# Fewer DMA ways for the last 68 streamed units of the 2-chunk cores, and fewer idle copies, in an 8-core hybrid encoder layer

## What was changed

The 2-chunk program's stream units from `K_MLP + 60` on (68 of them) are each fetched by three transfers, of rows 0 to 62, 63 to 125 and 126 to 127, in place of one of 128 rows. The semaphore counts are adapted (48 for such a unit in place of 16). A transfer of 128 rows is dealt out to 16 ways, 8 rows each; one of 63 rows to nine, 7 rows each. `STAY` goes from 108 to 33 copies in the 2-chunk program and from 38 to 20 in the 4-chunk program. The other programs fetch as before.

```diff
-STAY = {2: 108, 4: 38}
+STAY = {2: 33, 4: 20}
...
+FEW_WAYS = {2: K_MLP + 60}
+ROWS_OF_FEW = (slice(0, 63), slice(63, 126), slice(126, P))
...
-def ring_slots(early):
+def ring_slots(early, few_ways):
...
-        count[s] = count.get(s, 0) + 1
-        nth.append(count[s])
-    return slots, before, nth
+        count[s] = count.get(s, 0) + 16 * (1 if k < few_ways else len(ROWS_OF_FEW))
+        landed_at.append(count[s])
+    return slots, before, landed_at
...
-            RING_SLOT, RING_BEFORE, RING_NTH = EARLY_RING if TOKENS_FIRST else LATE_RING
+            few_ways = FEW_WAYS.get(NC, K_ALL)
+            RING_SLOT, RING_BEFORE, RING_LANDED = ring_slots(TOKENS_FIRST, few_ways)
...
-                    sp.dma_start(ring(k), w_stream[k]).then_inc(landed[RING_SLOT[k]], 16)
+                    if k < few_ways:
+                        sp.dma_start(ring(k), w_stream[k]).then_inc(landed[RING_SLOT[k]], 16)
+                    else:
+                        for rows_of in ROWS_OF_FEW:
+                            sp.dma_start(ring(k)[rows_of], w_stream[k][rows_of]).then_inc(landed[RING_SLOT[k]], 16)
...
-                    pe.wait_ge(landed[RING_SLOT[k]], 16 * RING_NTH[k])
+                    pe.wait_ge(landed[RING_SLOT[k]], RING_LANDED[k])
```

More of the change, by code:

```diff
@@ L128, in ring_slots @@
         del joins[K_B]
-    turn, slots, before, nth, last, count = [], [], [], [], {}, {}
+    turn, slots, before, landed_at, last, count = [], [], [], [], {}, {}
     for k in range(K_ALL):
@@ L141, in ring_slots @@
         last[s] = k
-        count[s] = count.get(s, 0) + 1
-        nth.append(count[s])
-    return slots, before, nth
-LATE_RING, EARLY_RING = ring_slots(False), ring_slots(True)
+        count[s] = count.get(s, 0) + 16 * (1 if k < few_ways else len(ROWS_OF_FEW))
+        landed_at.append(count[s])
+    return slots, before, landed_at
 K_EARLY_C = K_C + RING_B - 1
@@ L923, in previous_token @@
                 def previous_token(k):
-                    dve.wait_ge(landed[RING_SLOT[k]], 16 * RING_NTH[k])
+                    dve.wait_ge(landed[RING_SLOT[k]], RING_LANDED[k])
                     small = k < 4
```

## The computation

```python
h = h + jnp.concatenate([y_a, y_b, y_c], axis=-1) @ w_out[l]     # 2048 x 2048
xn = rms_norm(h, norm_x[l]); mn = rms_norm(mem, norm_mem[l])
q = xn @ x_wq[l]; k = mn @ x_wk[l]; v = mn @ x_wv[l]             # 2048 x 512 each
...
h = h + o @ x_wo[l]                                              # 512 x 2048
xn = rms_norm(h, norm_mlp[l])
h = h + jnp.square(jax.nn.relu(xn @ mlp_w1[l])) @ mlp_w2[l]      # 2048 x 8192, 8192 x 2048
return rms_norm(h, norm_final)
```

## The kernel as it stood

| | us |
|---|---|
| median of 3 runs | 988.26 (986.02 to 993.62) |
| the profiled execution, its own time | 990.19 |
| its span, slowest core (core 4, 8 chunks) | 988.5 |
| core 0 (8 chunks) | 986.2 |
| cores 1 and 5 (2 chunks) | 968.1 and 974.1 |
| cores 2 and 6 (6 chunks) | 934.8 and 937.0 |
| cores 3 and 7 (4 chunks) | 942.4 and 940.1 |

### One profiled run, no edit

How to read it: one execution, slowest core, us unless ns; L and a number is a source line. 1 busy time by engine, 2 the same in 40 slices (tenths; PEclk the granted TensorE clock), 3 DMA queues, 4 the chain that set the end, 5 groups by cost and what they waited for, 6 DMA issues and landing times.

```text
span 988.5 us, 23476 instructions; the slowest of 8 cores (934.8 to 988.5 us)
## 1 busy us (share of the span) xinstructions
PE 904.6 (92%) x10592; PEld 520.0 (53%) x10592; DVE 358.5 (36%) x734; ACT 218.9 (22%) x488; POOL 47.1 (5%) x104
## 2 busy tenths in 40 slices
PE   7899999999998989999999999999998777777774
PEld 6685558777776767777776534543332212212221
DVE  4577537666564656565654311011000000000001
ACT  5441103324343434342423311011000000000000
POOL 7630000000000000000000000000000000000000
PEclk9999999999999999999999999998999999999998
DMA  7668982111111111111318999999999999999994
GB/s 212 212 214 258 331 288 73 46 56 37 54 49 41 45 45 43 47 46 47 96 47 276 319 341 340 339 332 336 346 340 406 421 420 420 421 420 420 420 420 162
DMA packets 43756, 226.99 MB, mean 230 GB/s; under 512 B 5136, under 2 KB 6160, under 8 KB 20352
## 3 DMA queue, kind: packets, MB, share of 16 engines
q1 hardware_dynamic: 42368, 219.70, 62.1%
q0 software_dynamic: 1136, 5.68, 1.9%
q10 hardware_dynamic: 144, 0.03, 0.0%
HBM read 224.87 MB, written 0.52 MB: 228 GB/s over the span
## 4 chain that ended last, share of the span: by engine, by line
PE 70%; DMA 22%; POOL 3%; issue 2%; DVE 1%; ACT 0%; SPq 0%; POOLq 0%; DVEq 0%; ACTq 0%
PE ps L1335 11%; PE ps L1341 11%; DMA ring_c<-in_w_stream 9%; PE ps L1336 8%; PE ps L1337 8%; DMA ring_b<-in_w_stream 8%; PE ps L1744 6%; PE ps L1756 6%; DMA ring_a<-in_w_stream 5%; PE ps L1892 5%; PE ps L1612 2%; PE ps L1620 2%; PE ps L1420 1%; PE ps L1411 1%; PE ps L1402 1%
## 5 line engine op out<-in xcount | busy, mean ns | idle before, releaser
L1335 PE MATMUL ps<-act_hi,w_hi 128*128 128x512 f32 x336 | 149.2, 444 | 5.3 <-DVE w_lo L906 5.3
L1336 PE MATMUL ps<-act_lo,w_hi 128*128 128x512 f32 x336 | 133.2, 396 | 0.0
L1337 PE MATMUL ps<-act_hi,w_lo 128*128 128x512 f32 x336 | 132.9, 396 | 0.0
L1322 DVE TENSOR_TENSOR relu_ff<-relu_ff 128x512 f32<-128x512 f32 x8 | 5.5, 692 | 249.5 <-ACT relu_ff L888 249.5
L661 ACT ACTIVATE w_hi<-w_raw 128x512 fp32r<-128x512 f32 (+1 forms) x104 | 63.1, 610 | 111.6 <-PE ps L1337 110.1
L906 DVE TENSOR_TENSOR w_lo<-w_raw,w_hi 128x512 fp32r<-128x512 f32 (+1 forms) x104 | 71.0, 688 | 26.0 <-ACT w_hi L661 25.7
L1335 PEld LDWEIGHTS ps<-act_hi,w_hi 128*128 128x128 f32 x336 | 63.5, 189 | 29.6 <-issue 7.6
L1337 PEld LDWEIGHTS ps<-act_hi,w_lo 128*128 128x128 f32 x336 | 63.9, 190 | 14.8
L1336 PEld LDWEIGHTS ps<-act_lo,w_hi 128*128 128x128 f32 x336 | 64.1, 191 | 8.4 <-issue 0.2
L1744 PE MATMUL ps<-ring_b,ff_turned 128*64 128x512 f32 x208 | 49.8, 604 | 12.7 <-DMA ring_b<-in_w_stream 10.0
L661 ACT ACTIVATE ff_turned<-ps 128x512 f32<-128x512 f32 x8 | 4.8, 597 | 251.2 <-PE ps L1345 251.2
(11 more groups left out here) (339 smaller groups left out, 1308.5 us busy)
## 6 DMA issues: line engine op xcount, KB each, us to landing
ring_b<-in_w_stream SPq DMA_DIRECT2D x70, 1024.0 KB, 26.4
ring_c<-in_w_stream SPq DMA_DIRECT2D x61, 1024.0 KB, 26.7
ring_a<-in_w_stream SPq DMA_DIRECT2D x49, 1024.0 KB, 11.9
w_raw<-in_w_split SPq DMA_DIRECT2D x96, 256.0 KB, 3.5
x_t<-in_x_turned SPq DMA_DIRECT2D x8, 512.0 KB, 6.9
ring_a<-in_mem_turned POOLq DMA_DIRECT2D x1, 2048.0 KB, 9.0
w_raw<-in_w_lora SPq DMA_DIRECT2D x8, 128.0 KB, 5.7
ring_a<-in_a_bias POOLq DMA_DIRECT2D x1, 1024.0 KB, 5.5
```

Source lines behind the costliest of these rows:

```text
L1335: mm(dst, a_hi, b_hi, start=start, stop=False)
L1336: mm(dst, a_hi, b_lo, start=False, stop=False)
L1337: return mm(dst, a_lo, b_hi, start=False, stop=stop)
```

## Expected

The 8-chunk cores' stream was taken to set the end: 4 to 5 us before 682 us, plus 11 us to 746 us, less 3 us, sum 12 to 13 us faster. Forecast 976 us, range 967 to 987.

## On the chip

The edit cost 2.8% of the run time.

| | before | after |
|---|---|---|
| median, us | 987.14 (985.64 to 993.62, 4 runs) | 1017.88 (1011.09 to 1023.34, 4 runs) |
| ratio, 95% interval | | 1.0276 (1.0195 to 1.0357) |
| the profiled execution, its own time | 990.19 | 1023.34 |
| slowest core's span | 988.5 (core 4) | 1021.5 (core 1) |

A forecast was written before the change was run, and what follows sets the result against it.

The forecast's parts named there:

- The 8-chunk cores are bound by their stream, and the neighbour takes bandwidth from them: Core 4's final waits are for streamed units; less traffic from core 5 gives it 420 GB/s, 12 to 13 us gained.
- The 3 us taken off for bandwidth that might not be free: Deduction from core 4's gain: core 5 streams longer beside its final stretch, and 656 GB/s together may not be quite free.
- The ring fills first, and what comes before about 680 us counts little: Core 4, up to 682 us: some 16 MLP units landed against 18 the ring can hold, worth 4 to 5 us.
- Nine ways move 9/16 of what 16 move, so a unit takes 15 rows x 2.5/8 = 4.7 us: Core 5's last 68 units, from near 538 us: about 236 GB/s, 4.7 us each, stream ending near 855 us.
- Core 5's work ends near 876 us, and with 33 copies at 1.89 us it ends near 938 us: End of core 5: work after its stream to 876 us, then copies to 938 us, off the path.
- The named way to a slower kernel: A way of core 5 stays at contended speed: 5.7 us a unit, slowest core, end near 1,007 us; chance 0.10.
- the forecast's own stream: Core 5's last 68 units on nine ways at 4.7 us each, from near 538 us, forecast to end near 855 us.
- Fewer copies in the 4-chunk program change nothing: The 18 fewer copies of the 4-chunk cores touch nothing that sets the end.

## Afterwards

### Why the prediction was wrong

It said 976 us (967 to 987), faster. The kernel took 1017.88 us, 1.0276 times the time before (1.0195 to 1.0357).

**Main cause.** In the changed kernel the 2-chunk cores fetch their last 68 units of 1 MB in transfers of rows 0 to 62 and 63 to 125, and each of these writes into about one half of the 128 partitions. Such a transfer was slow on nine ways and on 16. On nine ways cores 1 and 5 moved 183 and 191 GB/s from 550 to 850 us. With only the rows dealt out differently (every second row, so that each transfer reaches across all partitions; still nine ways) both moved 209 GB/s in that stretch, and the kernel took 977.33 us, 0.9894 of the time before (0.9867 to 0.9921). On 16 ways, halves of a unit came at 220 to 226 GB/s when they were written into one half of the partitions, both from neighbouring source rows and from every second one, and at 409 to 420 GB/s when they were written into every second partition from neighbouring source rows. Behind the slow stream stood 33 idle copies, some 65 us, and so the late stream set the end of the kernel.

The Trainium skill, page "SBUF — State Buffer", section "Door 1: The DMA port swizzle", has the rule: partitions 0 to 63 reach 8 of the 16 DMA ports of the memory and 64 to 127 the other 8, with about 218 GB/s as the bound for 8 ports. The traces agree in size: halves of a unit came at 220 to 226 GB/s on 16 ways, slightly above that figure, and the measured rate decides. That 63 rows go to nine ways follows from the Trainium skill, page "DMA: Bandwidth & Descriptors", section "Why a DMA increments its semaphore by 16 and not by 1" (the largest number up to 16 that divides the rows). The DMA share of 0.57 agrees, as nine sixteenths are 0.56. That nine ways into one half moved only 183 to 191 GB/s, and nine ways across all partitions 209 and not more, stays unexplained.

Step by step:

- *The 8-chunk cores are bound by their stream, and the neighbour takes bandwidth from them: right.* In the profiled executions cores 0 and 4 ended at 974.0 and 972.2 us (before 986.2 and 988.5), a gain of 12 and 16 us; I had summed 12 to 13 us. Over 12 executions before and 4 after, the later of the two ended at 986.1 and 975.4 us on average, a gain of 11 us. The 3 us taken off for bandwidth that might not be free are not confirmed: the 8-chunk cores had their full 420 GB/s beside the neighbour's 183 to 190. Without them the sum would have been 15 to 16 us, more than the average gain, so that some other term of it was too large; which one, no run shows.
- *The ring fills first, and what comes before about 680 us counts little: right.* The DMA share of core 4 fell from 0.99 to 0.81 from 650 to 700 us, as SyncE waited for free slots of the ring.
- *Nine ways move 9/16 of what 16 move, so a unit takes 15 rows x 2.5/8 = 4.7 us: this step failed.* It priced a way by its rows alone, with the time per row of a whole 128-row transfer. At 183 to 190 GB/s a unit took 5.5 to 5.7 us, so 68 units took 55 to 70 us more than forecast. With every second row in a transfer, at 209 GB/s, a unit took 5.0 us: most of the excess came from the cut into halves, and some 0.3 us a unit stays open.
- *Core 5's work ends near 876 us, and with 33 copies at 1.89 us it ends near 938 us: wrong by that term.* In the profiled execution core 5 stored its output at 922.8 us and ended at 990.8 us; core 1 stored its output at 953.6 us and ended at 1021.5 us. With every second row in a transfer they stored it at 874.5 and 886.3 us. The copies were priced nearly rightly (1.91 us each, 1.98 with the gap behind it), but they came to lie on the path. With the 33 copies left out, and the slow stream kept, the kernel took 978.18 us, 0.9882 of before (0.9815 to 0.9949).
- *The named way to a slower kernel: right in its size, wrong in its reason.* It had 5.7 us a unit and an end near 1,007 us, because the ways would stay at the speed that they have beside a busy neighbour. But with the nine-way units moved forward, beside a neighbour that moved only 45 to 71 GB/s, nine ways moved 179 to 211 GB/s too. So its number came near by luck. It got too small a chance (0.10). (Its sum is 2 us short: 68 units of 5.7 us from 538 us, 21 us of work and the copies end near 1,009 us. In the same way the forecast's own stream would end near 857 and not 855 us. Neither changes the outcome.)
- *Fewer copies in the 4-chunk program change nothing: right for the end.* Cores 3 and 7 ended at 908.2 and 910.9 us (before 942.4 and 940.1), cores 2 and 6 at 935.1 and 933.6 us, as before; none of them sets the end.

Not foreseen either: the smaller copy counts alone, with all units on 16 ways, made the kernel slower too, 999.93 us, ratio 1.0118 (1.0038 to 1.0199). The 2-chunk cores then ended at 804 and 792 us, and the last unit of the 8-chunk core 0 landed at 984.5 us and not at 971.8 us, with one way of 16 at work in the last 14 us. The cause is open. It has no part in the changed kernel, whose 8-chunk cores show no such lag (last units at 959 and 958 us).

### What to carry to other kernels

When a transfer is cut into pieces of rows, look at which partitions each piece reaches, not only at its bytes and its number of ways: deal the rows out with a stride over all 128 partitions. When one core is slowed in order to relieve another, work out the end of the slowed core with a measured rate of just that form of transfer, and keep idle work behind it well short of the path.

### What the runs showed of the hardware

- A 1 MB tile of 128 x 8 KB in two transfers: 220 to 226 GB/s into contiguous halves of the partitions, 409 to 420 GB/s into every second partition, at a DMA share of 1.02 and 1.01. So a full DMA share does not tell the rate; read the GB/s beside it.
- The same tile in transfers of 48, 48 and 32 neighbouring rows on 16 ways: 259 to 262 GB/s on core 1 and 238 to 242 on core 5, from 550 to 700 us. In transfers of 63, 63 and 2 rows on nine ways: 183 and 191 GB/s with neighbouring rows, 209 GB/s on both cores with every second row.
- Two cores of a pair on 16 ways each moved about 345 GB/s each. While one of them moved 183 to 262 GB/s, because its transfers were cut as above, the other had 416 to 420 GB/s.
- With the smaller copy counts and all units on 16 ways, the 2-chunk cores ended some 190 us before their 8-chunk neighbours, and one way of the neighbours came late (last unit of core 0 at 984.5 us, not 971.8 us). With another cut of the units and the same early end, one 8-chunk core had the late way and the other had not (1004.0 and 982.4 us), so that an early end of the neighbour does not bring it each time. With nine ways and no copies in the 2-chunk program, whose cores ended at 917 and 936 us, no such lag was seen, and the time was 978.18 us.
